# Seven Strassen products in four of eleven iterations of two more up projections of an fp32 block kernel

## The chip, the cores and the metric

The kernel runs on one core of one Trainium2 chip. The metric is the time of one execution on the device, in microseconds (us). The engines are named as the profile names them: PE (TensorE), ACT (ScalarE), DVE (VectorE), POOL (GpSimd) and SP (SyncE, which issues the weight loads).

## What is computed

Two transformer blocks on 512 tokens of width 1024, in float32. Three feed-forward layers are in them, and the change is in the first two (layers 0 and 1 below). Cut to what matters:

```python
def conv_ffn(xn, w_up, conv_w, w_down):       # layers 0 and 1
    up = xn @ w_up                            # 1024 x (2 * 2816)
    a, g = jnp.split(up, 2, axis=-1)
    a = causal_dwconv(a, conv_w)              # three taps along the tokens
    return (jax.nn.silu(a) * g) @ w_down

    gu = h2 @ w_ffn_in[l]                     # layer 2: the same without the convolution
    x = x + (jax.nn.silu(ff_gate) * ff_up) @ w_ffn_out[l]
```

xn is x times a per-feature gain times a per-token factor (the row norm). The kernel multiplies by the gain before the product and by the row norm after it.

## The kernel before

Everything lies transposed: features on the 128 partitions, the 512 tokens along the free axis. A weight tile of 128 columns is a *unit*: 8 tiles of 128 x 128. float32 accuracy comes from three products per tile: each weight W is split into a high part WH and a rest WL, each activation into XH and XL, and WH·XH + WH·XL + WL·XH is summed in a PSUM bank. A plain unit is thus 24 matmuls of 512 columns (`unit`, lines 694 to 704).

**Order of the work.** Each engine runs a queue written out by hand; semaphores join them. SP loads a unit (512 KB) into one of four buffers RAW0 to RAW3. POOL makes WH and WL from it into a ring of four slots (lines 681 and 684, a unit in two halves). PE multiplies. DVE takes the result out of PSUM and scales it by the row norm W[0]. ACT does the SiLU (line 1514) and the rounding of the gated result to HH (line 1519, `high`); DVE subtracts to get HL.

**A plain iteration of an up projection** makes two gated tiles (q = 0, 1) from four units, a and g for each, in PSUM banks 0 to 3. `half(i, q)` is DVE's part of one tile: a times norm (line 2216), three taps in layers 0 and 1 (2098 to 2100), g times norm (2224), the gate's product (2227), the rest HL (2229). PE may write a bank again once DVE has taken the tile before out of it. There are 11 iterations in each of the three layers.

**A Strassen iteration** (`SEVEN`, layer 2 alone, iterations 2 to 7) makes the two a tiles, a 256 x 512 result over 1024 features, as a 2 x 2 block product in seven half-size products: 4 tiles x 3 matmuls of 256 columns each, 84 in all (`seven_products`, lines 792 to 794). The g tiles stay plain (lines 806 to 808, 48 matmuls of 512 columns). It needs:

- Sums of activations, four, made once per layer on DVE (`operand(0)` to `operand(3)`, lines 2154 to 2161) in the buffers TF, rounded by ACT to TH (`operand_high`, 1552), the rest TL by DVE (`operand_low`, 2168).
- Sums of weights per iteration, three, on DVE (`add_weights`, lines 2140, 2142, 2143), once RAW0 and RAW1 are loaded; a fourth on POOL (line 662), after POOL's fifth use.
- Eleven *uses* of half a ring slot per iteration (uses 0 to 6 for the products, 7 to 10 for g): ACT makes the high half (`round_use`, line 1539), POOL the rest (line 658). `low_at` tells PE that a use is ready.
- On DVE, five sums of products out of PSUM, called here one to five (lines 2183, 2188, 2191, 2193, 2197). ACT copies the first product out (`keep_first`, 1558) and later the finished bank 0 (1584).

Two waits matter below. The seventh product (q = 6) adds into bank 3, so it waits until DVE's sum three has read bank 3:

```python
elif q == 6:
    pe.wait_ge(sem("combined"), combined_count(l, t, 3))
```

and in ACT's queue the order of uses differs with `conv` (layers 0 and 1) and without:

```python
if more:
    round_use(nx + 5)
    if conv:
        round_use(nx + 6)
        round_use(nx + 7)
        keep_first(t + 1)
silu(i, 1)
high(i, 0)
if more and not conv:
    round_use(nx + 6)
```

Use nx + 6 waits for POOL's sum of line 662. The branch with `conv` runs in no layer of the kernel before.

## Time and profile before

| | us |
|---|---|
| median of three runs | 2079.74 (2079.59 to 2079.76) |
| the profiled execution | 2079.68 |
| its span in the trace | 2077.9 |
| PE busy | 2070.8 (100%) |
| POOL busy | 1517.2 (73%) |
| DVE busy | 1029.4 (50%) |
| ACT busy | 545.4 (26%) |

The profiled execution's own time is 1.8 us more than its span. PE's clock is at full speed in all 40 slices of the page. A matmul's duration in the trace reaches into the next one, so pace is read from one start to the next, not from durations.

### The profile page before, as it was taken

The numbers are of one execution on the slowest core, as the hardware profiler recorded it, in microseconds if no ns is written. First come the engines' busy times: TensorE is split into PE (matmuls) and PEld (weight loads), VectorE is DVE, ScalarE is ACT, GpSimd is POOL, SyncE is SP. The second block draws the span as 40 slices with busy tenths as digits, with TensorE's granted clock in tenths as the row PEclk, the third lists the DMA queues.
The fourth block names the chain that finished last, engine by engine and source line by source line (L and its number), as shares of the span: only waits on it lengthen the run. The fifth ranks groups of instructions, "written<-read, shape, count | busy, mean of one in ns | idle before, by whom it ended". The sixth has DMA issues, their size and how long they took to land.

```text
span 2077.9 us, 28873 instructions
## 1 busy us (share of the span) xinstructions
PE 2070.8 (100%) x10328; PEld 1738.8 (84%) x10328; DVE 1029.4 (50%) x1527; ACT 545.4 (26%) x1085; POOL 1517.2 (73%) x1551
## 2 busy tenths in 40 slices
PE   9999999999999999999999999999999999999999
PEld 8888888888788878888888888889888888998887
DVE  6566655521456665755541167446753247663100
ACT  2002111100267674211100044222343114441000
POOL 7888888867864546888877776556555796898675
PEclk9999999999999999999999999999999999999999
DMA  5333333323333222333323332223222332433333
GB/s 158 101 89 101 96 101 91 101 84 91 109 103 91 82 82 81 95 95 97 97 86 98 97 97 72 72 61 102 72 71 72 91 102 82 122 98 96 86 91 97
DMA packets 368176, 192.63 MB, mean 93 GB/s; under 512 B 8672, under 2 KB 364608, under 8 KB 368080
## 3 DMA queue, kind: packets, MB, share of 16 engines
q1 hardware_dynamic: 365280, 186.52, 31.1%
q10 hardware_dynamic: 2800, 4.83, 0.7%
q8 instruction: 60, 0.98, 0.2%
q14 instruction: 36, 0.29, 0.0%
HBM read 189.19 MB, written 2.13 MB: 92 GB/s over the span
## 4 chain that ended last, share of the span: by engine, by line
PE 97%; DVE 2%; ACT 1%; DMA 0%; issue 0%; SPq 0%; DVEq 0%; ACTq 0%
PE PS L701 20%; PE PS L702 20%; PE PS L703 20%; PE PS L1073 3%; PE PS L1075 3%; PE PS L1074 3%; PE PS L1089 2%; PE PS L1090 2%; PE PS L1091 2%; PE PS L915 1%; PE PS L916 1%; PE PS L917 1%; PE PS L806 1%; PE PS L807 1%; PE PS L808 1%; PE PS L792 1%
## 5 line engine op out<-in xcount | busy, mean ns | idle before, releaser
L684 POOL TENSOR_TENSOR RING<-RAW,RING 128x512 fp32r<-128x512 f32 (+1 forms) x656 | 909.2, 1386 | 54.7
L681 POOL TENSOR_SCALAR RING<-RAW 128x512 fp32r<-128x512 f32 (+1 forms) x656 | 484.2, 738 | 350.0 <-PE PS L1075 91.5
L701 PE MATMUL PS<-XH,RING 128*128 128x512 f32 x1104 | 430.1, 390 | 0.0
L703 PE MATMUL PS<-XH,RING 128*128 128x512 f32 x1104 | 429.6, 389 | 0.0
L702 PE MATMUL PS<-XL,RING 128*128 128x512 f32 x1104 | 429.6, 389 | 0.0
L701 PEld LDWEIGHTS PS<-XH,RING 128*128 128x128 f32 x1104 | 207.2, 188 | 44.2 <-issue 1.1
L703 PEld LDWEIGHTS PS<-XH,RING 128*128 128x128 f32 x1104 | 207.3, 188 | 43.3
L702 PEld LDWEIGHTS PS<-XL,RING 128*128 128x128 f32 x1104 | 207.3, 188 | 42.6 <-issue 0.2
L701 PE MATMUL PS<-HH,RING 128*128 128x512 f32 x528 | 205.6, 389 | 0.0
L703 PE MATMUL PS<-HH,RING 128*128 128x512 f32 x528 | 205.5, 389 | 0.0
L702 PE MATMUL PS<-HL,RING 128*128 128x512 f32 x528 | 205.4, 389 | 0.0
L2093 DVE TENSOR_TENSOR XT<-PS,XT 128x512 f32<-128x512 f32 (+1 forms) x47 | 32.5, 692 | 325.6 <-PE PS L703 325.5
L1514 ACT ACTIVATE W<-W 128x512 f32<-128x512 f32 x66 | 41.8, 633 | 342.0 <-DVE W L2100 306.8
L679 POOL TENSOR_TENSOR COL<-COL 128x1 f32<-128x1 f32 x163 | 35.2, 216 | 115.7 <-PE PS L703 109.4
L703 PEld LDWEIGHTS PS<-HH,RING 128*128 128x128 f32 x528 | 99.1, 188 | 20.7
L702 PEld LDWEIGHTS PS<-HL,RING 128*128 128x128 f32 x528 | 99.1, 188 | 20.7
L701 PEld LDWEIGHTS PS<-HH,RING 128*128 128x128 f32 x528 | 99.1, 188 | 20.2
L1495 ACT ACTIVATE W<-XT 128x512 f32<-128x512 f32 (+1 forms) x40 | 25.3, 633 | 317.4 <-DVE XT L2093 241.8
L1073 PE MATMUL PS<-XH,RING 128*128 128x512 f32 x232 | 95.2, 410 | 0.0
L1089 PE MATMUL PS<-RING,XH 128*128 128x256 f32 x320 | 92.2, 288 | 0.0
L1075 PE MATMUL PS<-XH,RING 128*128 128x512 f32 x232 | 90.7, 391 | 0.0
L1091 PE MATMUL PS<-RING,XL 128*128 128x256 f32 x320 | 90.5, 283 | 0.0
(386 smaller groups left out, 3944.0 us busy)
## 6 DMA issues: line engine op xcount, KB each, us to landing
RAW<-in_ffn_w_up SPq DMA_DIRECT2D x88, 512.0 KB, 3.6
RAW<-in_w_in SPq DMA_DIRECT2D x52, 512.0 KB, 3.5
RAW<-in_w_ffn_in SPq DMA_DIRECT2D x44, 512.0 KB, 3.7
RAW<-in_ffn_w_down SPq DMA_DIRECT2D x32, 512.0 KB, 3.7
RAW<-in_a_w_in SPq DMA_DIRECT2D x24, 512.0 KB, 3.7
RAW<-in_b_w_qg SPq DMA_DIRECT2D x16, 512.0 KB, 3.9
...
```

The costliest lines, as they stand in the source:

```text
L681: hi = pool.tensor_scalar(WH[s][:, k0_:k1, :], RAW[r][:, k0_:k1, :], 1.0, 1.0, ALU.mult, ALU.mult)
L684: lo = pool.tensor_tensor(WL[s][:, k0_:k1, :], RAW[r][:, k0_:k1, :], WH[s][:, k0_:k1, :].bitcast(F32), ALU.subtract)
L701: pe.matmul(o, WH[s][:, k, :], xh[:, k0 + k, :], start=first and k == 0, stop=False)
L702: pe.matmul(o, WH[s][:, k, :], xl[:, k0 + k, :], start=False, stop=False)
L703: mm = pe.matmul(o, WL[s][:, k, :], xh[:, k0 + k, :], start=False, stop=last and k == nk - 1)
L1073: pe.matmul(o, WH[s][:, k, :], xh[:, k, :], start=k == 0, stop=False)
L1074: pe.matmul(o, WH[s][:, k, :], xl[:, k, :], start=False, stop=False)
L1075: mm = pe.matmul(o, WL[s][:, k, :], xh[:, k, :], start=False, stop=k == KT - 1)
L1089: pe.matmul(o, XH[:, k, c], RING[:, s:s + 2, 0, k, :], start=k == 0, stop=False)
L1090: pe.matmul(o, XH[:, k, c], RING[:, s:s + 2, 1, k, :], start=False, stop=False)
L1091: mm = pe.matmul(o, XL[:, k, c], RING[:, s:s + 2, 0, k, :], start=False, stop=k == KT - 1)
L1514: act.activation(u, u, ACT.Silu).then_inc(sem("ffn_silu"), 1)
```

## The change

Layers 0 and 1 get Strassen iterations too, iterations 4 to 7. The row norm of these layers is copied into PSUM bank 7 (`tensor_copy(PS[:, 7, :], ...)`) and the two a tiles are multiplied by it from there. Operand sums are spread over the halves of iterations 0 to 3, and TF is moved out of the way of the tiles that these write. The first Strassen iteration of each layer, layer 2 too, gets an entry of its own on DVE, `entry`, in place of `half(last, 1, 3)` and of the first sums in `seven`.

```diff
--- before.py
+++ after.py
@@ -60,7 +60,7 @@
 N_PRM = 96
 N_FC = 3 * FT
 N_IDLE = 12
-SEVEN = {2: range(2, 8)}
+SEVEN = {0: range(4, 8), 1: range(4, 8), 2: range(2, 8)}
 SEVEN_USES = 11
 HALF = 256
 
@@ -251,7 +251,7 @@
 
         TH = at("TH", [P, 4, 4, HALF], F32R, BIG + 28 * KB)
         TL = at("TL", [P, 4, 4, HALF], F32R, BIG + 72 * KB)
-        TF = [at(f"TF{c}", [P, 4, HALF], F32, BIG + (6 + 4 * c) * KB) for c in range(5)]
+        TF = [at(f"TF{c}", [P, 4, HALF], F32, BIG + (18, 22, 60, 64, 68)[c] * KB) for c in range(5)]
         SUM1 = at("SUM1", [P, 4, P], F32, W_at[8])
         SUM2 = at("SUM2", [P, 4, P], F32, W_at[9])
         U3 = W[5][:, 0:HALF]
@@ -532,13 +532,13 @@
             return KT + earlier(l, 5) + 5 * t + k
 
         def added_count(l, t, k):
-            return earlier(l, 3, 8) + (6 + k if t == 0 else 11 + 3 * (t - 1) + k)
+            return earlier(l, 3, 8) + ((8 if l < 2 else 6) + k if t == 0 else 11 + 3 * (t - 1) + k)
 
         def tf_count(l, c):
-            return earlier(l, 3, 8) + (1, 2, 4, 10)[c]
+            return earlier(l, 3, 8) + ((1, 2, 4, 6) if l < 2 else (1, 2, 4, 10))[c]
 
         def t_count(l, c):
-            return earlier(l, 3, 8) + (3, 5, 6, 11)[c]
+            return earlier(l, 3, 8) + ((3, 5, 7, 8) if l < 2 else (3, 5, 6, 11))[c]
 
         SEVEN_SRC = [RAW[0][:, 0:4, :], SUM2[:, :, :], RAW[1][:, 0:4, :], SUM1[:, :, :], RAW[0][:, 4:8, :], RAW[1][:, 4:8, :],
                      RAW[0][:, 4:8, :], RAW[2][:, 0:4, :], RAW[2][:, 4:8, :], RAW[3][:, 0:4, :], RAW[3][:, 4:8, :]]
@@ -1611,27 +1611,37 @@
                     high(0, 0)
                     operand_high(0)
                     last = SEVEN[l].start - 1
-                    if last == 1:
-                        operand_high(1)
-                    silu(0, 1)
-                    high(0, 1)
-                    if last > 1:
+                    if conv:
+                        silu(0, 1)
+                        high(0, 1)
                         operand_high(1)
                         silu(1, 0)
                         high(1, 0)
-                        operand_high(2)
                         silu(1, 1)
                         high(1, 1)
+                        operand_high(2)
+                        silu(2, 0)
+                        high(2, 0)
+                        silu(2, 1)
+                        high(2, 1)
+                        operand_high(3)
                     else:
+                        operand_high(1)
+                        silu(0, 1)
+                        high(0, 1)
                         operand_high(2)
                     round_use(0)
                     silu(last, 0)
                     high(last, 0)
                     for use in range(1, 6):
                         round_use(use)
-                    operand_high(3)
-                    silu(last, 1)
-                    keep_first(0)
+                    if conv:
+                        keep_first(0)
+                        silu(last, 1)
+                    else:
+                        operand_high(3)
+                        silu(last, 1)
+                        keep_first(0)
                     high(last, 1)
                     round_use(6)
                     seven()
@@ -2168,27 +2178,39 @@
                     dve.tensor_tensor(TL[:, c], TF[1 + c][:, :, :], TH[:, c].bitcast(F32), ALU.subtract).then_inc(
                         sem("seven_added"), 1)
 
+                done = sem("combined")
+                first = 1 if with_conv else 3
+                a = [W[first + q][:, 2:S + 2] if with_conv else W[first + q][:, 0:S] for q in range(2)]
+                p1, u2 = a[0][:, 0:HALF], a[0][:, HALF:S]
+
+                def sum_one(t):
+
+                    dve.wait_ge(sem("taken"), taken_count(l, t, 1))
+                    dve.wait_ge(sem("used"), used_count(l, t, 2))
+                    dve.tensor_tensor(u2, PS[:, 1, 0:HALF], p1, ALU.add).then_inc(done, 1)
+
+                def sum_two(t):
+
+                    dve.wait_ge(done, combined_count(l, t, 1))
+                    dve.wait_ge(sem("used"), used_count(l, t, 3))
+                    dve.tensor_tensor(U3, PS[:, 2, 0:HALF], u2, ALU.add).then_inc(done, 1)
+
+                def sum_three(t):
+
+                    dve.wait_ge(done, combined_count(l, t, 2))
+                    dve.wait_ge(sem("used"), used_count(l, t, 4))
+                    dve.tensor_tensor(a[1][:, HALF:S], U3, PS[:, 3, 0:HALF], ALU.subtract).then_inc(done, 1)
+
                 def seven():
 
-                    done = sem("combined")
-                    first = 1 if with_conv else 3
-                    a = [W[first + q][:, 2:S + 2] if with_conv else W[first + q][:, 0:S] for q in range(2)]
-                    p1, u2 = a[0][:, 0:HALF], a[0][:, HALF:S]
                     for t, i in enumerate(SEVEN[l]):
                         m = 2 * i
                         if t > 0:
                             gated(i - 1, 1)
-                        dve.wait_ge(sem("taken"), taken_count(l, t, 1))
-                        dve.wait_ge(sem("used"), used_count(l, t, 2))
-                        dve.tensor_tensor(u2, PS[:, 1, 0:HALF], p1, ALU.add).then_inc(done, 1)
-                        if t > 0:
+                            sum_one(t)
                             low(i - 1, 1)
-                        dve.wait_ge(done, combined_count(l, t, 1))
-                        dve.wait_ge(sem("used"), used_count(l, t, 3))
-                        dve.tensor_tensor(U3, PS[:, 2, 0:HALF], u2, ALU.add).then_inc(done, 1)
-                        dve.wait_ge(done, combined_count(l, t, 2))
-                        dve.wait_ge(sem("used"), used_count(l, t, 4))
-                        dve.tensor_tensor(a[1][:, HALF:S], U3, PS[:, 3, 0:HALF], ALU.subtract).then_inc(done, 1)
+                            sum_two(t)
+                            sum_three(t)
                         dve.wait_ge(sem("used"), used_count(l, t, 6))
                         dve.tensor_tensor(a[1][:, 0:HALF], PS[:, 4, 0:HALF], U3, ALU.add).then_inc(done, 1)
                         if t + 1 < len(SEVEN[l]):
@@ -2198,7 +2220,7 @@
                         dve.wait_ge(done, combined_count(l, t, 5))
                         dve.wait_ge(sem("taken"), taken_count(l, t, 2))
                         for q in range(2):
-                            dve.tensor_tensor(a[q], a[q], W[0][:, 0:S], ALU.mult).then_inc(sem("ffn_a"), 1)
+                            dve.tensor_tensor(a[q], a[q], PS[:, 7, :] if with_conv else W[0][:, 0:S], ALU.mult).then_inc(sem("ffn_a"), 1)
                         if with_conv:
                             for q in range(2):
                                 dve.wait_ge(sem("taken"), taken_count(l, t, 3 + q))
@@ -2208,7 +2230,7 @@
                     gated(SEVEN[l].stop - 1, 1)
                     low(SEVEN[l].stop - 1, 1)
 
-                def half(i, q, between=None):
+                def half(i, q):
 
                     m = 2 * i + q
                     a, u, g = W[1 + q], W[3 + q][:, 0:S], W[5 + q][:, 0:S]
@@ -2218,8 +2240,6 @@
                     if with_conv:
                         dve.wait_ge(sem("ffn_a"), m + l * FT + 1)
                         convolve(m, q).then_inc(sem("ffn_u"), 1)
-                    if between is not None:
-                        operand_low(between)
                     dve.wait_ge(unit_done, pu.unit(i, 2 * q + 1) + 1)
                     dve.tensor_tensor(g, PS[:, 2 * q + 1, :], W[0][:, 0:S], ALU.mult).then_inc(sem("ffn_g"), 1)
                     dve.wait_ge(sem("ffn_g"), m + l * FT + 1)
@@ -2228,22 +2248,56 @@
                     dve.wait_ge(sem("ffn_high"), m + l * FT + 1)
                     dve.tensor_tensor(tile(HL, m), g, tile(HH, m).bitcast(F32), ALU.subtract).then_inc(sem("ffn_low"), 1)
 
+                def entry(i):
+
+                    m = 2 * i + 1
+                    u, g = W[4][:, 0:S], W[6][:, 0:S]
+                    dve.wait_ge(unit_done, pu.unit(i, 2) + 1)
+                    dve.tensor_tensor(W[2][:, 2:S + 2] if with_conv else u, PS[:, 2, :], W[0][:, 0:S],
+                                      ALU.mult).then_inc(sem("ffn_a"), 1)
+                    dve.wait_ge(unit_done, pu.unit(i, 3) + 1)
+                    dve.tensor_tensor(g, PS[:, 3, :], W[0][:, 0:S], ALU.mult).then_inc(sem("ffn_g"), 1)
+                    if with_conv:
+                        dve.wait_ge(sem("ffn_a"), m + l * FT + 1)
+                        convolve(m, 1).then_inc(sem("ffn_u"), 1)
+                        sum_one(0)
+                        sum_two(0)
+                    else:
+                        operand_low(3)
+                    dve.wait_ge(sem("ffn_g"), m + l * FT + 1)
+                    dve.wait_ge(sem("ffn_silu"), m + l * FT + 1)
+                    dve.tensor_tensor(g, g, u, ALU.mult).then_inc(sem("ffn_h"), 1)
+                    if with_conv:
+                        dve.wait_ge(sem("ffn_h"), m + l * FT + 1)
+                    else:
+                        sum_one(0)
+                        sum_two(0)
+                    low(i, 1)
+                    sum_three(0)
+
                 def body(i):
                     for q in range(2):
                         half(i, q)
                 if l in SEVEN:
+                    last = SEVEN[l].start - 1
                     half(0, 0)
                     operand(0)
-                    last = SEVEN[l].start - 1
-                    if last > 1:
+                    if with_conv:
+                        link(dve.tensor_copy(PS[:, 7, :], W[0][:, 0:S]))
                         half(0, 1)
                         operand(1)
                         half(1, 0)
                         operand_low(0)
+                        half(1, 1)
                         operand(2)
-                        half(1, 1)
+                        half(2, 0)
                         operand_low(1)
+                        half(2, 1)
+                        operand(3)
+                        half(last, 0)
                         operand_low(2)
+                        operand_low(3)
+                        add_weights(0)
                     else:
                         operand(1)
                         operand_low(0)
@@ -2251,10 +2305,10 @@
                         operand(2)
                         operand_low(1)
                         operand_low(2)
-                    half(last, 0)
-                    add_weights(0)
-                    operand(3)
-                    half(last, 1, 3)
+                        half(last, 0)
+                        add_weights(0)
+                        operand(3)
+                    entry(last)
                     seven()
                     pu = ph[f"rest{l}"]
                     loop(dve, FT // 2, body, steps, start=SEVEN[l].stop)
```

Three places of the order. **DVE, the end of the plain iterations of layer 2** (W_65 is the row norm, W_67 and W_69 the last a and g tile, L2168 becomes L2178). Before:

```order
L2161 SCALAR_TENSOR_TENSOR TF_94<-XT,PRM,TF_92 128x256 x4
L2216 TENSOR_TENSOR W_67<-PS,W_65 128x512
L2168 TENSOR_TENSOR TL<-TF_94,TH 128x1024
L2224 TENSOR_TENSOR W_69<-PS,W_65 128x512
L2227 TENSOR_TENSOR W_69<-W_69,W_67 128x512
L2229 TENSOR_TENSOR HL<-W_69,HH 128x512
```

and now:

```order
L2171 SCALAR_TENSOR_TENSOR TF_94<-XT,PRM,TF_92 128x256 x4
L2256 TENSOR_TENSOR W_67<-PS,W_65 128x512
L2259 TENSOR_TENSOR W_69<-PS,W_65 128x512
L2178 TENSOR_TENSOR TL<-TF_94,TH 128x1024
L2269 TENSOR_TENSOR W_69<-W_69,W_67 128x512
L2190 TENSOR_TENSOR W_66<-PS,W_66 128x256
```

The g tile is taken out of PSUM ahead of the operand's rest.

**DVE, the same place in layer 0** (W_73 and W_74 the a tiles, W_66 and W_67 the convolved ones, SUM and RAW_61 the weight sums): where there was a loop over plain halves there is now, from the first half of iteration 3 on:

```order
L2238 TENSOR_TENSOR W_73<-PS,W_65 128x512
L2108 TENSOR_SCALAR W_66<-W_73,FC 128x512
L2109 SCALAR_TENSOR_TENSOR W_66<-W_73,FC,W_66 128x512
L2110 SCALAR_TENSOR_TENSOR W_66<-W_73,FC,W_66 128x512
L2244 TENSOR_TENSOR W_68<-PS,W_65 128x512
L2247 TENSOR_TENSOR W_68<-W_68,W_66 128x512
L2249 TENSOR_TENSOR HL<-W_68,HH 128x512
L2178 TENSOR_TENSOR TL<-TF_93,TH 128x1024
L2178 TENSOR_TENSOR TL<-TF_94,TH 128x1024
L2150 TENSOR_TENSOR SUM_95<-RAW_61 128x512
L2152 TENSOR_TENSOR SUM_96<-SUM_95,RAW_60 128x512
L2153 TENSOR_TENSOR RAW_61<-RAW_60,RAW_61 128x512
```

The weight sums of the first Strassen iteration stand behind a whole half and two rests.

**ACT, from one Strassen iteration to the next.** Layer 2 (before and now): use nx + 6 (the first row that waits for low_made) stands behind the two SiLUs and the first rounding:

```order
L1539 CAST RING<-RAW_61 128x512 [waits unit_done]
L1514 ACTIVATE W_67<-W_67 128x512 [waits ffn_a]
L1519 CAST HH<-W_68 128x512 [waits ffn_h]
L1539 CAST RING<-RAW_60 128x512 [waits low_made,used]
L1539 CAST RING<-RAW_62 128x512 [waits weights_loaded2,unit_done]
L1558 COPY W_66<-PS 128x256 [waits ffn_h,used]
```

and in layers 0 and 1 now:

```order
L1539 CAST RING<-RAW_61 128x512 [waits unit_done]
L1539 CAST RING<-RAW_60 128x512 [waits low_made,used]
L1539 CAST RING<-RAW_62 128x512 [waits weights_loaded2,unit_done]
L1558 COPY W_73<-PS 128x256 [waits ffn_u,used]
L1514 ACTIVATE W_67<-W_67 128x512 [waits ffn_u]
L1519 CAST HH<-W_68 128x512 [waits ffn_h]
```

There the second SiLU and the rounding of the first tile stand behind use nx + 6.

## Rows read from the trace of the kernel before

**Rows 1.** The page, part 4: the chain that ended last, by engine.

```profile
PE 97%; DVE 2%; ACT 1%; DMA 0%; issue 0%; SPq 0%; DVEq 0%; ACTq 0%
```

**Rows 2.** Groups of instructions by line and shape: count, busy us, mean ns of one.

```profile
L684 POOL TENSOR_TENSOR RING<-RAW,RING 128x512 fp32r<-128x512 f32 x632 | 886.7, 1403 | 52.7
L681 POOL TENSOR_SCALAR RING<-RAW 128x512 fp32r<-128x512 f32 x632 | 468.3, 741 | 350.0 <-PE PS L1075 91.5 <-PE PS L703 72.6 <-PE PS L1091 62.9
...
L2099 DVE SCALAR_TENSOR_TENSOR W<-W,FC,W 128x512 f32<-128x512 f32 x44 | 62.5, 1421 | 6.0 <-DVE W L2098 1.7
...
L2100 DVE SCALAR_TENSOR_TENSOR W<-W,FC,W 128x512 f32<-128x512 f32 x44 | 41.8, 951 | 6.0 <-DVE W L2099 1.5
...
L2201 DVE TENSOR_TENSOR W<-W,W 128x512 f32<-128x512 f32 x12 | 19.3, 1647 | 0.2
```

**Rows 3.** Timeline of PE, layer 2's Strassen iterations: start us, duration, idle before.

```profile
1758.82 0.28 PE L792 MATMUL PS<-XH,RING 128*128 128x256 f32 x1
...
1764.03 0.36 PE L792 MATMUL PS<-TH,RING 128*128 128x256 f32 x1 [0.56 <-issue]
...
1780.76 0.28 PE L792 MATMUL PS<-XH,RING 128*128 128x256 f32 x1
...
1801.74 0.28 PE L792 MATMUL PS<-XH,RING 128*128 128x256 f32 x1
```

**Rows 4.** Timeline of DVE, plain halves of layer 0 and of layer 1.

```profile
202.09 0.69 DVE L2216 TENSOR_TENSOR W<-PS,W 128x512 f32<-128x512 f32 x1
...
210.89 0.68 DVE L2216 TENSOR_TENSOR W<-PS,W 128x512 f32<-128x512 f32 x1
...
217.87 0.69 DVE L2216 TENSOR_TENSOR W<-PS,W 128x512 f32<-128x512 f32 x1
...
259.81 0.69 DVE L2216 TENSOR_TENSOR W<-PS,W 128x512 f32<-128x512 f32 x1 [2.33 <-PE PS L703]
...
270.69 0.69 DVE L2216 TENSOR_TENSOR W<-PS,W 128x512 f32<-128x512 f32 x1 [2.32 <-PE PS L703]
...
855.72 0.69 DVE L2216 TENSOR_TENSOR W<-PS,W 128x512 f32<-128x512 f32 x1
...
862.92 0.68 DVE L2216 TENSOR_TENSOR W<-PS,W 128x512 f32<-128x512 f32 x1
```

**Rows 5.** Timeline of DVE, layer 2: operands, entry and first two Strassen iterations.

```profile
1734.77 3.44 DVE L2154 SCALAR_TENSOR_TENSOR TF<-XT,PRM,TF 128x256 f32<-128x256 f32 x4
1738.24 3.98 DVE L2156 SCALAR_TENSOR_TENSOR TF<-XT,PRM,TF 128x256 f32<-128x256 f32 x4
...
1746.84 1.67 DVE L2158 SCALAR_TENSOR_TENSOR TF<-XT,PRM,TF 128x256 f32<-128x256 f32 x4
...
1754.27 0.68 DVE L2140 TENSOR_TENSOR SUM<-RAW 128x512 f32<-128x512 f32 x1
...
1762.11 1.22 DVE L2168 TENSOR_TENSOR TL<-TF,TH 128x1024 fp32r<-128x1024 f32 x1 [0.39 <-ACT TH L1552]
1763.25 0.68 DVE L2224 TENSOR_TENSOR W<-PS,W 128x512 f32<-128x512 f32 x1
...
1773.09 1.58 DVE L2140 TENSOR_TENSOR SUM<-RAW 128x512 f32<-128x512 f32 x1 [4.05 <-DMA RAW<-in_w_ffn_in]
...
1782.12 1.02 DVE L2130 TENSOR_TENSOR HL<-W,HH 128x512 fp32r<-128x512 f32 x1 [0.69 <-ACT HH L1519]
...
1783.77 1.07 DVE L2125 TENSOR_TENSOR W<-W,W 128x512 f32<-128x512 f32 x1
...
1788.18 0.42 DVE L2191 TENSOR_TENSOR W<-W,PS 128x256 f32<-128x256 f32 x1
```

**Rows 6.** Timeline of POOL, layer 2: use 1 of the first iteration, line 662 of the second.

```profile
1756.47 1.37 POOL L658 TENSOR_TENSOR RING<-SUM,RING 128x512 fp32r<-128x512 f32 x1 [4.40 <-ACT RING L1539]
...
1782.67 1.63 POOL L662 TENSOR_TENSOR RAW<-SUM,RAW 128x512 f32<-128x512 f32 x1
```

**Rows 7.** Timeline of ACT, layer 2: two roundings behind POOL's sum of line 662.

```profile
1784.38 1.14 ACT L1539 CAST RING<-RAW 128x512 fp32r<-128x512 f32 x2 [2.29 <-POOL RAW L662]
```

## The prediction

> **What bounds the kernel.** I read the chain of waits first: 97% of it is PE [rows 1], so time is won or lost only where PE's queue gets shorter or longer. Next PE's own timeline in layer 2, the one place where Strassen iterations already run: one lasts 20.98 us from its first matmul to the next one's (1780.76 to 1801.74) [rows 3]. Then the plain halves of layers 0 and 1 on DVE, which show PE's pace there and how far DVE lags behind it [rows 4]. Last, DVE, POOL and ACT in layer 2's first Strassen iterations, to see how long the path from weight sums to sum three is [rows 5 to 7].
>
> **What PE saves.** In layer 0 the a tile is taken out of PSUM at 259.81 and 270.69, each time as soon as PE gives it [rows 4]: 10.88 us per half, 21.76 per iteration. A Strassen iteration takes 0.78 less. Eight of them save **6.2 us** if PE never waits. The Trainium skill (TensorE: Matmul & The Clock Gate, section "Wait — 56ns, not 53.3ns?") gives matmul spacing as columns over 2.4 GHz plus about 2.5 ns. By it the saving would be 1.19 us each, 9.5 in all, and the sum below 3.3 us lower; the measured 20.98 us per iteration decides against it.
>
> **Layer 2's entry.** PE starts q = 3 at 1764.03, 0.56 idle [rows 3], because the last g tile leaves PSUM only at 1763.25, behind an operand rest of 1.22 us [rows 5]. The change puts that tile ahead of the rest, so q = 3 starts on time. Next late is use 5 on POOL, which is about on time. I take **0.7 us** won (0.56 idle and the restart), bounds 0 and 1.
>
> **When the weight sums of layer 0 are ready.** Unlike layer 2, DVE is behind from the start here: its first half starts at 202.09 and the second at 210.89 [rows 4], while PE runs ahead. PE would begin the first Strassen iteration at T = 270.69 + 5.44 - 0.2 = 275.9. DVE must do by then, from 210.9 on:
>
> - Six halves. With POOL working beside it a half takes 8.80, 6.98 or 7.20 us (202.09 to 210.89 to 217.87; 855.72 to 862.92) [rows 4]; I take the mean, 7.7.
> - Four operand sums: 3.44 and 3.98 with POOL busy, 1.67 with POOL idle [rows 5].
> - Four operand rests of 1.2 [rows 5].
> - The copy of the norm to PSUM. No row shows it. It lies between the 0.68 of an undisturbed 128x512 operation (1754.27) and the 1.58 of a delayed one (1773.09) [rows 5], on the far ends 0.4 and 3; I take 0.9.
>
> POOL's last plain unit can be split only when PE frees its slot at T - 21.8 = 254.1. The split is two roundings of 0.74 and two subtractions of 1.40 [rows 2], so POOL is idle from 258.4. From there a half needs about 5.7, an estimate: 6.98 less what its two-input operations had over the 0.68 of one alone.
>
> So: operand 214.3, copy 215.2, half 222.9, operand 226.9, half 234.6, rest 235.8, half 243.5, operand 247.2, half 254.9, rest 256.1, half (POOL idle for most of it) 262.5, operand 264.2, half 269.9, two rests 272.3. Weight sums start then, and POOL's use 1 follows 2.2 us later, as in layer 2 (1754.27 to 1756.47) [rows 5, 6]: at 274.5, that is **T - 1.4**. In layer 2 use 1 was at its PE start - 2.35 (1758.82) [rows 3, 6]. Bounds: not before T - 3.1, since g of iteration 3 leaves PE only at T - 10.7 and 5.4 of DVE work follow with the 2.2; with every half at 8.80, T + 3.5. PE's plain units meanwhile don't wait: a bank is needed again two halves later, and the closest call leaves 5 us.
>
> **The second Strassen iteration.** The sums of its weights need RAW0 and RAW1, free after POOL's use 6, then loaded: in layer 2 they start 16.6 us after use 1 (1756.47 to 1773.09) [rows 5, 6], here at A = T + 15.2. POOL's own sum, line 662, ends 11.2 after A (1782.67 + 1.63) [rows 6]. In layers 0 and 1 ACT has then still to do use nx + 6, nx + 7, the copy of the first product, the second SiLU and the first rounding, one behind the other. Two such roundings take 1.14 [rows 7], so the five take 2.5. Behind them on DVE: rest 1.0, g out of PSUM 0.7, product 1.1 (1782.12, 1783.77 [rows 5]); ACT's rounding 0.7; rest 1.0; sums two and three 0.9. Together 7.9 with the hand-overs, so **sum three ends A + 19.0**.
>
> The nearest row is layer 2's own: sum three ends at 1788.60, A + 15.5 [rows 5]. DVE alone would make it 18.3 here: plus two taps on two tiles, 2 x (1.42 + 0.95) = 4.7, less what the product with the norm gains from PSUM, 2 x (1.65 - 0.69) = 1.9 [rows 2, 5]. So the bounds are 15.5 and 20, and I take ACT's order, 19.0, because it is the later of two paths built from rows.
>
> PE's q = 6 of this iteration, undelayed, would start at T + 20.98 + 8.63 = T + 29.6 (six products of 12 matmuls, 0.12 each, before it). It waits for sum three at T + 15.2 + 19.0 + 0.1 = T + 34.3, where a delay at the entry is included. **PE loses 4.7 us per layer**, 9.4 in two; layer 1 starts as late (half 7.20 instead of 8.80, but from a later norm). Everything behind q = 6 on PE, the g units too, shifts with it.
>
> In the third and fourth iterations nothing more is lost: weight sums to weight sums takes 18.8 in layer 2 (1754.27 to 1773.09) [rows 5] against 20.98 of PE, so the path gains on PE each time. The rest of the kernel is untouched. Extra ACT work, and the loads, which are the same bytes, lie beside PE.
>
> **Sum:** 9.4 - 6.2 - 0.7 = +2.5 us on the profiled 2079.7: **2082 us**. That execution is 0.06 below the median of the runs, which changes nothing. A measurement of this kernel can tell about 0.2%, 4.2 us, from no change, so this forecast reads as "same, leaning slower". Its own range: lag T - 3.1 with 18.3 gives 2.3 per layer, 2077.4; lag T + 0 gives 6.1, 2085.
>
> **Rivals.**
>
> - *No wait at q = 6.* If sum three ended 15.5 after A as in layer 2 and DVE were early (T - 3.1), it would be in time, and PE keeps all: 6.2 + 0.7, **2072.8**. For it: layer 2's PE does not wait there once it is running. Against it: taps and ACT's order. 0.14, with all ways to more than 4.2 faster.
> - *DVE late at the entry: slower.* If a half beside POOL costs 8.80 and not 7.7, use 1 comes at T + 3.5, PE waits already at q = 1, and each layer loses 9.6: 19.2 - 6.9, **2092**; half that lag gives 2088. It decides against the change once use 1 is later than about T - 0.6. For it: one of three rows is 8.80; against it: two are near 7. The Trainium skill (SBUF — State Buffer, section "Who interferes with whom") says that a DVE instruction with two SBUF inputs and a GpSimd instruction that reads SBUF exclude each other for a whole instruction. By that rule each of a half's four such operations can wait out a POOL subtraction, and the sum would be this rival's; the row of 8.80 agrees, those of 6.98 and 7.20 don't. 0.22.
> - *A wait in every iteration.* If the taps slow POOL's uses so much that its loop of 18.8 becomes 22, the third and fourth iterations lose 1 us each too: +4, **2086**. For it: the same exclusion between DVE and POOL; against it: it takes 2.2 us of loss before PE sees any. 0.09.
>
> That the change does nothing is excluded: the order shows the products in the queues.
>
> **Numbers.** The forecast has 0.55, of which 0.09 lies above 2083.9. Faster by over 0.2%: 0.14. Slower: 0.22 + 0.09 + 0.09 = 0.40. Same: 0.46. The range, 2075.5 to 2089, takes in the forecast, the third rival and half of the second; some 0.1 lies below and 0.07 above.
>
> **What would show it.** Right: in layers 0 and 1 one wait of PE of some 3 to 5 us ahead of the seventh product of the second Strassen iteration, released by DVE's sum three; smaller waits in the first iteration; none later; no wait at q = 3 in layer 2; plain iterations unchanged at 10.88 per half. Wrong: no such wait (the chain from A is shorter than 19), a wait of over 3 us at q = 1 of the first iteration (DVE late), or waits in the third and fourth iterations (POOL's loop).

## The result and the profile after

The changed kernel takes **2088.94 us** (median of 4 runs, 2088.36 to 2090.14) where the kernel before takes 2079.75 beside it: 1.0045 times as long (95% interval 1.0033 to 1.0057). It is slower, by 9.2 us; the forecast was 2082. The profiled execution took 2088.47 us with a span 8.8 longer than before, and the rest of this section is about that one.

Where the 8.8 us lie is read from the starts of PE's stages in both timelines. Up to the first product of layer 0's down projection (428.25 before, 430.98 after): +2.7. In the attention: +0.9. In layer 1: +5.4. From there to the end: -0.3. The page after, parts 1 and 4:

```profile
PE 2068.7 (99%) x10616; PEld 1749.8 (84%) x10616; DVE 1135.6 (54%) x1617; ACT 619.2 (30%) x1221; POOL 1510.9 (72%) x1479
...
PE 86%; DVE 8%; ACT 2%; issue 1%; POOL 1%; DMA 1%; SPq 0%; DVEq 0%; ACTq 0%
```

PE is as busy as before, but its share of the chain fell from 97% [rows 1] to 86%, and DVE has 8%: the chain now runs through DVE where PE waits for it. How long it waits is not in the shares (a run below that is as fast as before has 89%), but in PE's timeline. Layers 0 and 1, Strassen iterations (the first row of each is T; in brackets the idle time ahead and who ended it):

```profile
275.94 0.28 PE L792 MATMUL PS<-XH,RING 128*128 128x256 f32 x1
...
285.90 0.38 PE L792 MATMUL PS<-TH,RING 128*128 128x256 f32 x1 [1.68 <-POOL RING L658]
...
311.34 0.35 PE L792 MATMUL PS<-XH,RING 128*128 128x256 f32 x1 [2.76 <-DVE W L2202]
...
323.75 0.28 PE L792 MATMUL PS<-XH,RING 128*128 128x256 f32 x1
...
344.73 0.28 PE L792 MATMUL PS<-XH,RING 128*128 128x256 f32 x1
...
365.70 0.39 PE L701 MATMUL PS<-XH,RING 128*128 128x512 f32 x1
...
931.25 0.28 PE L792 MATMUL PS<-XH,RING 128*128 128x256 f32 x1
...
934.12 0.39 PE L792 MATMUL PS<-TH,RING 128*128 128x256 f32 x1 [1.28 <-POOL RING L658]
...
942.34 0.39 PE L792 MATMUL PS<-TH,RING 128*128 128x256 f32 x1 [1.69 <-POOL RING L658]
...
967.78 0.36 PE L792 MATMUL PS<-XH,RING 128*128 128x256 f32 x1 [2.77 <-DVE W L2202]
...
1023.74 0.39 PE L701 MATMUL PS<-XH,RING 128*128 128x512 f32 x1
```

The third iteration lasts 344.73 - 323.75 = 20.98 us and the fourth 365.70 - 344.73 = 20.97: what [rows 3] showed for layer 2. In the first iteration PE waits for POOL at q = 5, in layer 1 at q = 1 too; in the second it waits for sum three (line 2202) at q = 6. The four iterations of layer 0 last 365.70 - 275.94 = 89.76 us, 5.84 over four times 20.98; those of layer 1 (931.25 to 1023.74) lose 8.57 by the same reckoning. A plain run of four would be 87.04, so layer 0 costs 2.7 more than before and layer 1 5.4: the two steps above.

Layer 1 loses more than its waits. The windows of the changed kernel (stretch, its length, then busy time and instructions of PE, PEld, DVE, ACT, POOL, the granted clock, the DMA share, GB/s), behind the wait of layer 0 and behind that of layer 1:

```profile
312.00:318.00 6.00, 6.00 (x32) 5.12 (x31) 5.70 (x7) 2.88 (x5) 4.66 (x4) 1.00 0.46 135
...
966.00:972.00 6.00, 4.22 (x18) 3.76 (x19) 5.52 (x8) 2.11 (x5) 4.78 (x4) 0.74 0.83 248
```

Behind the wait at 967.78 the granted clock is 0.74 in the mean of six us: TensorE runs at the lower of its two levels, 1.2 instead of 2.4 GHz, for some microseconds, and matmuls of 512 columns start 0.43 apart instead of 0.227. By the starts, the matmuls of 968.81 to 972.45 take 3.64 us instead of 2.07: 1.6 us lost. Behind the same wait in layer 0 the clock stays at 1.00.

DVE's and POOL's timeline, layer 0 up to sum three of the second iteration, and layer 1's use 1:

```profile
234.24 0.68 DVE L2238 TENSOR_TENSOR W<-PS,W 128x512 f32<-128x512 f32 x1
...
256.01 0.68 DVE L2238 TENSOR_TENSOR W<-PS,W 128x512 f32<-128x512 f32 x1
...
258.78 1.60 POOL L684 TENSOR_TENSOR RING<-RAW,RING 128x512 fp32r<-128x512 f32 x1
...
263.69 1.67 DVE L2171 SCALAR_TENSOR_TENSOR TF<-XT,PRM,TF 128x256 f32<-128x256 f32 x4
265.38 0.69 DVE L2238 TENSOR_TENSOR W<-PS,W 128x512 f32<-128x512 f32 x1
...
267.42 1.67 DVE L2110 SCALAR_TENSOR_TENSOR W<-W,FC,W 128x512 f32<-128x512 f32 x1
...
271.85 2.35 DVE L2178 TENSOR_TENSOR TL<-TF,TH 128x1024 fp32r<-128x1024 f32 x2
274.12 0.69 DVE L2150 TENSOR_TENSOR SUM<-RAW 128x512 f32<-128x512 f32 x1
...
276.32 1.30 POOL L658 TENSOR_TENSOR RING<-SUM,RING 128x512 fp32r<-128x512 f32 x1 [7.78 <-ACT RING L1539]
...
292.43 1.45 DVE L2150 TENSOR_TENSOR SUM<-RAW 128x512 f32<-128x512 f32 x1 [4.37 <-DMA RAW<-in_ffn_w_up]
...
295.58 1.28 DVE L2223 TENSOR_TENSOR W<-W,PS 128x512 f32<-128x512 f32 x2
...
306.94 0.68 DVE L2132 TENSOR_TENSOR W<-PS,W 128x512 f32<-128x512 f32 x1
307.65 1.07 DVE L2135 TENSOR_TENSOR W<-W,W 128x512 f32<-128x512 f32 x1
308.64 0.41 DVE L2190 TENSOR_TENSOR W<-PS,W 128x256 f32<-128x256 f32 x1
309.41 0.99 DVE L2140 TENSOR_TENSOR HL<-W,HH 128x512 fp32r<-128x512 f32 x1 [0.35 <-ACT HH L1519]
310.32 0.41 DVE L2196 TENSOR_TENSOR W<-PS,W 128x256 f32<-128x256 f32 x1
310.77 0.42 DVE L2202 TENSOR_TENSOR W<-W,PS 128x256 f32<-128x256 f32 x1
...
932.79 1.28 POOL L658 TENSOR_TENSOR RING<-SUM,RING 128x512 fp32r<-128x512 f32 x1 [7.78 <-ACT RING L1539]
```

Weight sums start at 274.12 and use 1 at 276.32, T + 0.4; in layer 1 at T + 1.5. The second weight sums start 16.1 after use 1, when the load lands, and sum three ends 18.76 after them, at 311.19. The rows from 306.94 on are the ones to look at: g out of PSUM, its product and its rest (306.94, 307.65, 309.41) stand in DVE's queue ahead of and between the three sums of 0.4 that PE is waiting for.

In layer 2 the stage loses 0.70 us against six times 20.98, where it lost 0.96: the wait of 0.56 at q = 3 [rows 3] is gone, and three of 0.12 to 0.18 stand in its place, two of them (q = 5 and 6) for POOL's uses.

### The profile page after: what moved, and what is told of

Its sections match the earlier page's. It is cut to its first block, busy times and chain, and to the rows that moved or that the text cites. A ratio compares the mean times of both kernels' runs of the same rounds, so it can differ in the third digit from the quotient of the medians.

```text
span 2086.7 us, 28945 instructions
## 1 busy us (share of the span) xinstructions
PE 2068.7 (99%) x10616; PEld 1749.8 (84%) x10616; DVE 1135.6 (54%) x1617; ACT 619.2 (30%) x1221; POOL 1510.9 (72%) x1479
## 4 chain that ended last, share of the span: by engine, by line
PE 86%; DVE 8%; ACT 2%; issue 1%; POOL 1%; DMA 1%; SPq 0%; DVEq 0%; ACTq 0%
PE PS L701 15%; PE PS L702 15%; PE PS L703 15%; PE PS L1073 3%; PE PS L1075 3%; PE PS L1074 3%; PE PS L806 2%; PE PS L807 2%; PE PS L808 2%; PE PS L1089 2%; PE PS L1090 2%; PE PS L1091 2%; PE PS L792 2%; PE PS L794 2%; PE PS L793 2%
## 5 line engine op out<-in xcount | busy, mean ns | idle before, releaser
L684 POOL TENSOR_TENSOR RING<-RAW,RING 128x512 fp32r<-128x512 f32 x592 | 807.2, 1364 | 49.4
L681 POOL TENSOR_SCALAR RING<-RAW 128x512 fp32r<-128x512 f32 x592 | 435.1, 735 | 349.8 <-PE PS L1075 93.0
L701 PE MATMUL PS<-XH,RING 128*128 128x512 f32 x848 | 330.8, 390 | 0.0
L703 PE MATMUL PS<-XH,RING 128*128 128x512 f32 x848 | 330.3, 390 | 0.0
L702 PE MATMUL PS<-XL,RING 128*128 128x512 f32 x848 | 330.3, 389 | 0.0
L658 POOL TENSOR_TENSOR RING<-RAW,RING 128x512 fp32r<-128x512 f32 x126 | 189.1, 1523 | 30.2 <-ACT RING L1539 29.7
L701 PEld LDWEIGHTS PS<-XH,RING 128*128 128x128 f32 x848 | 159.2, 188 | 34.0 <-issue 1.1
L703 PEld LDWEIGHTS PS<-XH,RING 128*128 128x128 f32 x848 | 159.3, 188 | 33.1
L702 PEld LDWEIGHTS PS<-XL,RING 128*128 128x128 f32 x848 | 159.3, 188 | 33.0 <-issue 0.2
L1073 PE MATMUL PS<-XH,RING 128*128 128x512 f32 x232 | 95.3, 411 | 0.0
L1075 PE MATMUL PS<-XH,RING 128*128 128x512 f32 x232 | 90.8, 391 | 0.0
```

The source lines that it names most:

```text
L658: lo = pool.tensor_tensor(WL[s][:, k, :], SEVEN_SRC[q], WH[s][:, k, :].bitcast(F32), ALU.subtract)
L681: hi = pool.tensor_scalar(WH[s][:, k0_:k1, :], RAW[r][:, k0_:k1, :], 1.0, 1.0, ALU.mult, ALU.mult)
L684: lo = pool.tensor_tensor(WL[s][:, k0_:k1, :], RAW[r][:, k0_:k1, :], WH[s][:, k0_:k1, :].bitcast(F32), ALU.subtract)
L701: pe.matmul(o, WH[s][:, k, :], xh[:, k0 + k, :], start=first and k == 0, stop=False)
L702: pe.matmul(o, WH[s][:, k, :], xl[:, k0 + k, :], start=False, stop=False)
L703: mm = pe.matmul(o, WL[s][:, k, :], xh[:, k0 + k, :], start=False, stop=last and k == nk - 1)
```

## The experiments

My theory after the result: two losses that DVE makes, its lag at the entry and its order ahead of sum three, and a clock that falls because PE waits. Rivals are named with each run. Every edit is one of the changed kernel; losses are what a layer's four iterations take over 83.92 us (four times 20.98). The diffs are cut at each `...` and leave out counts of semaphores.

**The sums ahead of the last g tile.**

```diff
-                        if t > 0:
+                        if t > 0 and with_conv:
+                            sum_one(t)
+                            sum_two(t)
+                            sum_three(t)
+                            gated(i - 1, 1)
+                            low(i - 1, 1)
+                        elif t > 0:
                             gated(i - 1, 1)
                             sum_one(t)
...
```

> In layers 0 and 1 DVE computes sums one, two and three of a later Strassen iteration ahead of the last g tile, its product and its rest, and not between and behind them; nothing else moves. Theory (DVE's order: sum three is late because 2.8 us of other work of DVE's queue stands ahead of it): PE's wait at q = 6 of the second iteration falls from 2.92 us to under 0.3 in both layers, and the lower clock behind it in layer 1 (1.6 us) goes with it: 2088.9 - 2 x 2.8 - 1.6 = 2081.7, or 2083.3 if the clock falls all the same. Rival (PE is held by the weights of that iteration, which come late by the load and POOL): the wait stays and is then put down to POOL, 2088.9. The waits of the first iteration (2.3 and 3.6 us) stay with both.

Measured: **2079.89** (2079.25 to 2081.33), 1.0002 of before [0.9993, 1.0011]. DVE's timeline and the windows of layer 1:

```profile
307.02 0.41 DVE L2190 TENSOR_TENSOR W<-PS,W 128x256 f32<-128x256 f32 x1
307.46 0.42 DVE L2196 TENSOR_TENSOR W<-PS,W 128x256 f32<-128x256 f32 x1
307.92 0.42 DVE L2202 TENSOR_TENSOR W<-W,PS 128x256 f32<-128x256 f32 x1
```

```profile
966.00:972.00 6.00, 6.00 (x28) 4.99 (x27) 5.69 (x7) 3.52 (x6) 6.00 (x5) 1.00 0.29 87
```

Sum three ends at 308.34 and not at 311.19. PE has no wait at q = 6 in either layer, and the clock stays at 1.00. The losses fall to 2.99 and 4.11 (from 5.84 and 8.57): 7.3 us, as expected. The attention gives most of the rest: 0.4 less than before, where the change had 0.9 more. So the wait was DVE's order, and with three moved sums the whole loss of the change is gone, 1.3 us of it in the attention, for a reason that stays open; the rival, late weights, falls. Their move also puts the last g tile 1.3 us later, and nobody waits for it. What is left of the losses is the entry.

**The weight sums ahead of two operand rests.**

```diff
                         half(last, 0)
+                        add_weights(0)
                         operand_low(2)
                         operand_low(3)
-                        add_weights(0)
```

> In layers 0 and 1 DVE makes the first weight sums ahead of the last two operand rests, 2.35 us sooner; nothing else moves. Theory (DVE is late at the entry): POOL's use 1 comes 2.35 us sooner, PE's waits at q = 1 to 5 of the first iteration shrink from 2.3 and 3.6 us to under 0.3 and 1.3; the wait at q = 6 of the second iteration stays near 2.9, since PE and the sums come sooner by the same: 2088.9 - 2.1 - 2.3 = 2084.5. Rival (POOL's own pace sets these waits, its sum of line 662 between use 4 and use 5 above all): q = 1 gains, q = 5 stays at 1.8 in both layers, 2087.5. Rival (the rests were needed first): new waits for the operands at q = 2, over 2088.9.

Measured: **2091.09** (2087.97 to 2091.17), 1.0051 of before [1.0037, 1.0064]: no gain. DVE's, POOL's and PE's timeline at the entry of layer 0:

```profile
273.74 3.46 DVE L2178 TENSOR_TENSOR TL<-TF,TH 128x1024 fp32r<-128x1024 f32 x2
274.01 2.11 POOL L658 TENSOR_TENSOR RING<-SUM,RING 128x512 fp32r<-128x512 f32 x1 [5.50 <-ACT RING L1539]
276.09 2.27 POOL L658 TENSOR_TENSOR RING<-RAW,RING 128x512 fp32r<-128x512 f32 x1
...
287.62 0.39 PE L792 MATMUL PS<-XH,RING 128*128 128x256 f32 x1 [1.43 <-POOL RING L658]
```

Use 1 comes 2.3 us sooner, and then both sides pay: the two rests take 3.46 instead of 2.35, the uses beside them 2.11 and 2.27 instead of 1.30 and 1.48. DVE's entry is 1.1 us later for it; its product comes 2.0 later, ACT's rounding of use 6 stands in the queue behind that product's, and PE waits at q = 6 of the first iteration (the row above), where it didn't before. The wait at q = 6 of the second stays (2.98 and 2.97), and in this profile the clock falls behind it in both layers: losses 7.94 and 9.03. One fall more than in the changed kernel's profile is some 1.6 of the 2.6 us between the two profiles. All three expectations had a part of it, none the size: the lag is not a matter of order alone, since work put beside POOL grows.

**Both edits.**

> Both edits: sums one to three ahead of the last g tile, and the first weight sums ahead of two operand rests. Theory (two separate losses, DVE's lag at the entry and DVE's order at q = 6): the gains add up, 2088.9 - 7.2 - 4.4 = 2077.3, with each layer's four iterations within 1.5 us of 83.92. Rival (one and the same lag, which q = 6 only shows once more): not over the gain of the better one alone, 2082 to 2084.

Measured: **2081.96** (2080.43 to 2082.32), 1.0011 [1.0001, 1.0020]; losses 3.46 and 4.59, 0.5 over the first edit's alone in each layer. No wait at q = 6 of the second iteration, no lower clock. The gains don't add up; the second edit is a small loss here too.

**Strassen iterations in layer 2 alone** (`SEVEN = {2: range(2, 8)}`).

> Strassen iterations in layer 2 alone, as in the kernel before, with the changed kernel's code for their entry (the g tile ahead of the operand rest). It measures the term of 0.7 us by itself. By the trace of the changed kernel, where the stage gained 0.25 to 0.4: 2079.4. By the term as predicted: 2079.0. If the gain there was only part of the later stages' drift: 2079.7. The attention behind layer 0 takes what it took before, if its 0.9 us came with the other layers' part of the change.

Measured: **2079.42** (2078.97 to 2079.76), 0.9999 [0.9990, 1.0008], too near to tell from before. In the trace layer 2 gains 0.26, as in the changed kernel, and the attention takes what it took before.

**A sooner entry, with the sums ahead and without.**

```diff
                         high(2, 1)
+                        for use in range(4):
+                            round_use(use)
                         operand_high(3)
...
-                    round_use(0)
+                    if not conv:
+                        round_use(0)
...
-                    for use in range(1, 6):
+                    for use in range(4 if conv else 1, 7 if conv else 6):
                         round_use(use)
...
-                    round_use(6)
+                    if not conv:
+                        round_use(6)
...
+                    if with_conv:
+                        sum_three(0)
                     dve.wait_ge(sem("ffn_g"), m + l * FT + 1)
...
-                    sum_three(0)
+                    if not with_conv:
+                        sum_three(0)
...
                         half(2, 1)
+                        add_weights(0)
                         operand(3)
                         half(last, 0)
                         operand_low(2)
                         operand_low(3)
-                        add_weights(0)
```

> Sums one to three ahead of the last g tile, as in the run that removed the wait at q = 6, and in layers 0 and 1 a sooner entry: DVE makes the first weight sums ahead of the fourth operand sum and of the half of iteration 3, ACT rounds uses 0 to 3 behind the last rounding of iteration 2 and use 6 ahead of the last SiLU, and DVE makes sum three of the first iteration ahead of the product with g. Theory (the entry costs 3.0 and 4.1 us because POOL's uses start at T + 0.4 and T + 1.5 and then wait for its own sum and for ACT's queue): use 1 comes some 9 us before T, PE waits less than 1 us per layer, the stages of four iterations take 84 to 85 us: 2079.9 - 5 = 2075, below the kernel before. Rival (DVE and POOL shut each other out, so that POOL's uses beside the half of iteration 3 make DVE later by what they gain): DVE's last products, taps and operands come 2 to 4 us later, PE waits for DVE at q = 2 to 6 instead, 2078 to 2081.

> The sooner entry alone; sums one to three stand where the change has them, behind the last g tile. Theory (weight sums of the second iteration start 16 us after use 1 only because use 6 is rounded late; with use 6 sooner they start near T + 10, sum three ends 18.8 later at T + 29, and PE wants it at T + 29.6): no wait at q = 6 even so, the time is that of the run with both edits within 0.5. Rival (the path from the loads on is the same, and DVE's order alone decides): a wait of 2 to 3 us at q = 6 in both layers stays, 5 to 7 us above the run with both edits.

Measured: **2086.68** (2085.46 to 2087.86) with the sums ahead, **2094.68** (2093.46 to 2096.02) without. The waits that the two rivals forecast came, and both times lie above theirs (8.0 us between the two runs). The run with the sums ahead, DVE and PE in layer 0:

```profile
266.56 4.78 DVE L2175 SCALAR_TENSOR_TENSOR TF<-XT,PRM,TF 128x256 f32<-128x256 f32 x4
...
276.91 4.54 DVE L2182 TENSOR_TENSOR TL<-TF,TH 128x1024 fp32r<-128x1024 f32 x2
...
282.15 0.36 PE L792 MATMUL PS<-TH,RING 128*128 128x256 f32 x1 [3.34 <-DVE W L2266]
```

POOL's use 1 comes at T - 9, as meant, but the operand beside POOL takes 4.78 instead of 1.67 and the rests 4.54 instead of 2.35, so DVE takes the last a tile out of PSUM (line 2266) 5 us later and PE waits for that at q = 2: 3.3 us in layer 0, 4.5 in layer 1, with the clock lower behind both. Without the sums ahead, q = 6 of the second iteration waits 3.07 as well (2.94 in layer 1), though its weight sums start at 290.15 without waiting for a load. There the path has changed hands:

```profile
289.28 7.71 POOL L658 TENSOR_TENSOR RING<-RAW,RING 128x512 fp32r<-128x512 f32 x5 [5.32 <-ACT RING L1539]
...
305.57 1.14 ACT L1539 CAST RING<-RAW 128x512 fp32r<-128x512 f32 x2 [5.16 <-POOL RAW L662]
...
308.06 1.75 DVE L2144 TENSOR_TENSOR HL<-W,HH 128x512 fp32r<-128x512 f32 x1 [3.72 <-ACT HH L1519]
```

POOL works off five uses first, its sum of line 662 ends 15.3 us after the weight sums instead of 10.6, ACT waits 5.16 for it and DVE 3.72 for ACT, and sum three ends 23.5 after them. So A + 18.8 (A is the start of these weight sums) is a property of one order, not a constant, and the rival's reason, an unchanged path from the loads on, was wrong.

**The norm from SBUF.**

```diff
-                            dve.tensor_tensor(a[q], a[q], PS[:, 7, :] if with_conv else W[0][:, 0:S], ALU.mult).then_inc(sem("ffn_a"), 1)
+                            dve.tensor_tensor(a[q], a[q], W[0][:, 0:S], ALU.mult).then_inc(sem("ffn_a"), 1)
...
-                        link(dve.tensor_copy(PS[:, 7, :], W[0][:, 0:S]))
```

> The changed kernel with the row norms read from SBUF and not from a PSUM bank: the copy of the norms (0.69 us on DVE ahead of the entry) is left out, and the two products with the norm of each Strassen iteration have two SBUF inputs. Theory (DVE's two-input operations beside POOL take 1.65 and not 0.64, as the product did in layer 2): sum three ends 2.0 later, the wait at q = 6 grows from 2.9 to 4.9 us in both layers, the entry gains 0.7: 2088.9 + 4.0 - 1.4 = 2091.5, and up to 1.6 more if the clock falls in both layers. Rival (DVE waits for POOL and ACT anyway in that stretch, so the products hide): 2087.5 to 2089.

Measured: **2094.38** (2093.57 to 2094.64). DVE's products and PE's wait in layer 0:

```profile
295.20 3.38 DVE L2223 TENSOR_TENSOR W<-W,W 128x512 f32<-128x512 f32 x2
...
312.79 0.55 PE L792 MATMUL PS<-XH,RING 128*128 128x256 f32 x1 [4.61 <-DVE W L2202]
```

The same two products, beside the same POOL work, take 3.38 with both inputs in SBUF and 1.28 with one in PSUM; POOL's use beside them takes 1.76 instead of 1.30. The wait grows by 1.8 to 4.61 in layer 0 and 4.58 in layer 1, 0.6 is lost in the fourth iteration, and the clock falls in both layers; the entry, without the copy, gains 0.3 and 1.4. It is the cleanest look at the exclusion of DVE and POOL: of the two products only the place of one input differs. The Trainium skill (SBUF — State Buffer, section "Who interferes with whom") says that a DVE instruction with two SBUF inputs contends with a GpSimd instruction that reads SBUF. The run agrees with it: 3.38 against 1.28 us.

**ACT's order as in layer 2.**

```diff
                             round_use(nx + 5)
-                            if conv:
-                                round_use(nx + 6)
-                                round_use(nx + 7)
-                                keep_first(t + 1)
                         silu(i, 1)
                         high(i, 0)
-                        if more and not conv:
+                        if more and conv:
+                            keep_first(t + 1)
+                        if more:
                             round_use(nx + 6)
```

Use nx + 7 goes to the head of the next iteration.

> The changed kernel with ACT's order of a Strassen iteration as in layer 2: the last SiLU and the rounding of the first product stand ahead of uses nx + 6 and nx + 7 and of the copy of the first product. It tests the step of the prediction that ACT's queue sets the end of sum three at A + 19.0. If it does, sum three ends 1 to 2 us sooner, the wait at q = 6 falls to 1 to 2 us: 2085 to 2087. If DVE's own row of taps and products is as long (as the changed kernel's rows read: the product at 304.24 waits for nothing of ACT's): the wait stays within 0.3 of 2.92, 2088.9, or a little longer, since the copy of the first product comes later.

Measured: **2088.87** (2088.50 to 2090.06), the same. PE in layer 0:

```profile
306.01 0.35 PE L792 MATMUL PS<-XH,RING 128*128 128x256 f32 x1 [0.69 <-ACT W L1558]
...
311.00 0.47 PE L792 MATMUL PS<-XH,RING 128*128 128x256 f32 x1 [1.90 <-DVE W L2200]
```

The wait at q = 6 shrinks by 0.86, which ACT's order was worth; 0.69 is lost two products earlier, at q = 4, which now waits for the copy, and layer 1 loses 0.7 more in each of its last two iterations. ACT's and DVE's rows are nearly equally long; moving one gains what the other leaves. That the time comes out the same is in part chance: in this profile the clock falls behind the 1.90 us in layer 0 (0.72 in the mean of 311 to 317) and not behind the 1.89 in layer 1, so that layer 0 loses 7.52 instead of 5.84, and the attention takes 1.3 less than in the changed kernel.

**First taps on ACT, with the sums ahead and without.**

```diff
+                        first_tap(0, 1)
                         silu(0, 1)
...
+                def tapped_half(i, q):
...
+                    dve.tensor_tensor(g, PS[:, 2 * q + 1, :], W[0][:, 0:S], ALU.mult).then_inc(sem("ffn_g"), 1)
+                    dve.wait_ge(sem("taken"), tap_count(l, m))
+                    later_taps(m, q).then_inc(sem("ffn_u"), 1)
...
-                        half(0, 1)
+                        tapped_half(0, 1)
...
```

> Sums one to three ahead of the last g tile, as in the run that removed the wait at q = 6, and in layers 0 and 1 the first tap of five plain halves ahead of the entry (iterations 0 to 2 but for the first half) goes from DVE to ACT, as in the Strassen iterations; DVE takes g out of PSUM while ACT works. No work is put beside POOL that was not there. Theory (the entry waits because DVE reaches the weight sums late, and what it is short of is time, not order): each tap saves DVE 0.5 to 1.5 us, some 3 to 4 in all, less what it then waits for ACT and for PE's g; use 1 comes at T - 2 to T - 3, where layer 2 has it; the first iteration loses under 1 us in layer 0 and under 2 in layer 1: 2079.9 - 4.5 = 2075.4. Rival (the entry waits because POOL's uses and DVE's two-input operations slow each other, wherever they lie): the waits move and stay, 2079 to 2081.

> The first taps on ACT alone; sums one to three stand where the change has them. If the wait at q = 6 of the second iteration is measured from PE's own products (DVE's queue behind the fourth sum) it stays at 2.9 us in both layers, with the lower clock behind it in some: 2088.9 - 4.5 = 2084.4. If it is measured from the weight sums of that iteration, as the prediction has it (A + 19.0, A 16 us behind use 1), a sooner use 1 takes it along and PE's gain at the entry is lost again at q = 6 only as far as PE itself is sooner: the stages then lose 2.5 to 3 us at q = 6 too. Both give the same time; what tells them apart is whether the weight sums of the second iteration still wait for the load: then A is set by the weights.

Measured: **2076.26** (2075.86 to 2077.66), 0.9985 of before [0.9976, 0.9994], with the sums ahead; **2085.69** (2083.29 to 2087.44) without. POOL's and PE's timeline, the first of the two, layer 0 (the lines are 4 further down than in the changed kernel, 662 is its 658, 796 its 792):

```profile
275.13 1.30 POOL L662 TENSOR_TENSOR RING<-SUM,RING 128x512 fp32r<-128x512 f32 x1 [7.78 <-ACT RING L1543]
...
284.27 0.39 PE L796 MATMUL PS<-TH,RING 128*128 128x256 f32 x1 [0.95 <-POOL RING L662]
```

Use 1 now comes at T - 0.84 (T = 275.97) in layer 0 and at T - 0.85 in layer 1, sooner by 1.2 and 2.4, less than I expected in both. The losses are 1.73 and 1.75: the wait at q = 1 is gone, that at q = 5 is 0.95. It is faster than the kernel before by 3.4 us, and what was short at the entry was mainly DVE's time. Without the sums ahead the second weight sums still wait for the load (291.25, 16.0 after use 1) and sum three ends 18.9 after them: q = 6 waits 2.97 and 2.98, with a lower clock behind both. So in this order A is set by the weights, as predicted.

**Strassen iterations 5 to 7 in layers 0 and 1, sums ahead** (`SEVEN = {0: range(5, 8), 1: range(5, 8), 2: range(2, 8)}`, and the halves of iteration 3 behind operand(3)).

> Sums one to three ahead of the last g tile, and in layers 0 and 1 the Strassen iterations are 5 to 7 instead of 4 to 7: one more plain iteration gives DVE 21.76 us less the 15 that two halves cost it. Theory (DVE's lag at the entry, nothing else, makes PE wait there): the entry's waits go in both layers, and each layer keeps three times 0.78: 2079.7 - 4.7 - 0.3 = 2074.7. Rival (POOL's own pace with its sum between use 4 and use 5): the wait of 1.85 at q = 5 stays, each layer loses 2.3 as layer 0 did: 2079.3.

Measured: **2087.51** (2084.81 to 2089.51). In the stages the loss at the entry shrinks (three iterations lose 1.1 and 2.1 us) but does not go, as the theory had it: layer 1 still waits 1.25 at q = 5, and its 2.1 is near the rival's 2.3. The time is set by another loss that neither had: PE's first unit behind the down projection, in both layers,

```profile
551.50 0.50 PE L701 MATMUL PS<-XH,RING 128*128 128x512 f32 x1 [2.88 <-POOL RING L684]
...
1207.33 0.79 PE L1073 MATMUL PS<-XH,RING 128*128 128x512 f32 x1 [2.87 <-POOL RING L684]
```

waits 2.9 us for POOL's split and runs at the lower clock behind it, some 4.3 to 4.5 us at each place. POOL begins the split in layer 0 at 546.76, after 10.78 us idle that PE ended; in the run with the sums ahead and four iterations it begins at 544.00, after 6.70. Three iterations use 33 halves of the ring, an odd number. That this is why POOL is late there was not tried.

**The best version with its entry changed once more** (weight sums ahead of two rests, use 6 ahead of the last SiLU, sum three of the first iteration ahead of the product).

> The version so far best (sums one to three ahead of the last g tile, five first taps on ACT) with the entry changed once more in layers 0 and 1: weight sums ahead of the last two operand rests, use 6 rounded by ACT ahead of the last SiLU, sum three of the first iteration ahead of the product with g. Theory (what is left, 1.7 us per layer at q = 5, is POOL's sum of line 662 ahead of use 5, and 2.35 us sooner weight sums clear it, if neither use 6 nor sum three is late behind them): the stages of four iterations lose under 0.6 us each, 2076.3 - 2.3 = 2074. Rival (POOL's uses then run beside DVE's two rests, each makes the other longer, and what q = 5 gains comes back at q = 6, as it did when the weight sums alone were made sooner): 2076 to 2078.

Measured: **2077.42** (2075.84 to 2077.88), 0.9987 [0.9978, 0.9996]: no gain. q = 5 is on time, and PE waits two products later, for use 7:

```profile
285.53 2.17 ACT L1543 CAST RING<-RAW 128x512 fp32r<-128x512 f32 x4
...
287.60 0.50 PE L810 MATMUL PS<-XH,RING 128*128 128x512 f32 x1 [1.23 <-POOL RING L662]
```

ACT rounds use 7 only behind the last product's rounding, which DVE feeds later (its product with g takes 1.79 beside POOL's uses instead of 0.94). The rival had the time and the reason right, and the place one step too early: it named q = 6. Losses 1.80 and 1.77.

## Why the prediction was wrong

The sum, term by term (us on the span; measured in the changed kernel's trace):

| term | predicted | measured |
|---|---|---|
| eight iterations of 20.98 for 21.76 | -6.2 | -6.2 |
| layer 2's entry | -0.7 | -0.3 |
| PE's waits, layer 0 | +4.7 | +5.8 |
| PE's waits, layer 1 | +4.7 | +7.0 |
| lower clock, layer 1 | 0 | +1.6 |
| attention | 0 | +0.9 |
| sum | +2.5 | +8.8 |

- **What PE saves** held: no wait in the third and fourth iteration, 20.98 each.
- **The path to sum three** held: predicted 16.6 from use 1 to A, 19.0 from A on; measured 16.1 and 18.76, and PE wanted it near T + 29.7 + what it had lost, as worked out. Put what was measured into that sum and it gives 0.4 + 16.1 + 18.8 + 0.1 - 29.6 = 5.8 in layer 0 and 6.9 in layer 1, against 5.84 and 7.0. That ACT's order sets it was half right: undoing it is worth 0.86, then DVE's own row of taps and products ends last.
- **"When the weight sums of layer 0 are ready" is the step that failed.** Use 1 was forecast at T - 1.4 and came at T + 0.4 in layer 0 and T + 1.5 in layer 1. In layer 0 the sum held up to the fifth half: four halves beside POOL took 7.20, 7.38, 9.79 (from 234.24) and 7.39, 7.9 in the mean where it had 7.7, the operand sums took less than it had, and DVE began the fifth half at 256.01 where it had 256.1. The lag of 1.8 us came behind that: the last two halves took 7.68 and 6.47, not 6.4 and 5.7. POOL was idle from 260.4 and not from 258.4, and a tap at 267.42 still met its use 0 (1.67). "Layer 1 starts as late" was passed over in half a sentence and cost 1.2 more. There DVE began the fifth half at 914.31, which is 2.9 later against T than in the sum: four halves took 7.9 in the mean again, and two operand rests, priced at 1.2 each, took 2.2 and 1.6 beside POOL.
- **The rival "DVE late at the entry"** is what happened in its effect: its point was T - 0.6, and use 1 came later than that in both layers. It had 0.22; the forecast's own DVE times lay 0.8 us from its point. Its price did not come: it had a half beside POOL at 8.80, and its sign, a wait of over 3 us at q = 1, came as 1.28 in layer 1 and 0.14 in layer 0. That its time for half the lag, 2088, is near the measured one is in part luck: 2.5 us of the loss are the clock and the attention, which it did not have. Its mechanism, the exclusion of DVE and POOL, was right: the norm from SBUF and the weight sums moved beside POOL show it at 1.69 against 0.64 for one product and 2.11 against 1.30 for one use.
- **The clock** had no term. No row of before shows a fall, since PE hardly waits there. A wait of PE of some 3 us should have had a price above its own length.
- **Layer 2's entry**: the wait went, as forecast, and use 5 on POOL, "about on time" in the forecast, and use 6 were next late, by 0.16 and 0.18; with 0.12 at q = 2 and the restarts 0.7 is still lost there.
- **The attention**: one split rest of DVE met POOL (the first row is before, the second the changed kernel),

```profile
584.47 0.69 DVE L2323 TENSOR_TENSOR HSQL<-HSQ,HSQH 128x512 fp32r<-128x512 f32 x1 [3.60 <-ACT HSQH L1656]
...
587.41 1.47 DVE L2377 TENSOR_TENSOR HSQL<-HSQ,HSQH 128x512 fp32r<-128x512 f32 x1 [3.60 <-ACT HSQH L1666]
```

1.47 where it took 0.69 before, and PE waited 1.09 for it, 1.0 more than before. The attention took 0.9 to 1.2 more in five of the other runs and 0.2 to 0.5 less in five. What shifts it is open.

The chances (slower 0.40, same 0.46) were nearer than the number: 2088.9 is at the end of the range.
